# A two-layer trunk: the second down product by channel halves, x turned and normed in pieces, positions read as rows, sine's table first, ten idle products fewer

**Profile.** The page is one execution under the profiler, slowest core; times in us unless marked ns, Lnnn a source line. Parts: engine busy times, 40 slices in busy tenths (PEclk is TensorE's granted clock), DMA queues, the critical chain, the costliest instruction groups (busy, mean ns, idle before and its releaser), DMA issues.

```text
span 1407.1 us, 17624 instructions
## 1 busy us (share of the span) xinstructions
PE 1386.4 (99%) x7337; PEld 834.8 (59%) x7337; DVE 562.4 (40%) x886; ACT 365.3 (26%) x587; POOL 6.3 (0%) x36
## 2 busy tenths in 40 slices
PE   8999999999999999999999999999999999999996
PEld 7899888644454444444488988884444444444542
DVE  6796645532221222222278956454221222122223
ACT  6554442311111101111165553431110111111111
POOL 0000000000000000000000000000000000000000
PEclk9999999999999999999999999999999999999999
DMA  9655757999999999999955557589999999999995
GB/s 300 210 182 179 270 197 275 377 410 429 428 428 427 428 427 429 425 428 419 408 195 194 211 183 265 187 353 360 430 426 427 427 428 428 426 428 427 425 420 218
DMA packets 84035, 490.19 MB, mean 348 GB/s; under 512 B 10300, under 2 KB 13428, under 8 KB 53236
## 3 DMA queue, kind: packets, MB, share of 16 engines
q1 hardware_dynamic: 83584, 489.03, 86.4%
q10 hardware_dynamic: 372, 0.03, 0.0%
HBM read 487.99 MB, written 1.05 MB: 348 GB/s over the span
## 4 chain that ended last, share of the span: by engine, by line
PE 88%; DVE 8%; issue 2%; ACT 2%; DMA 0%; DVEq 0%; SPq 0%; ACTq 0%
PE psB L1784 32%; PE psC L1795 16%; PE psB L1483 12%; PE psA L1483 10%; PE psA L1773 9%; PE psA L1810 3%; DVE parts L1007 3%; PE psA L1811 2%; DVE score_work L1107 1%; DVE top L1106 1%; ACT parts L783 1%; PE psD L1840 1%; PE psA L1548 1%; PE psB L1509 0%; PE psD L1825 0%
## 5 line engine op out<-in xcount | busy, mean ns | idle before, releaser
L1784 PE MATMUL psB<-slots,uT 128*64 128x512 f32 x2048 | 458.8, 595 | 0.0
L1784 PEld LDWEIGHTS psB<-slots,uT 128*64 128x64 f32 x2048 | 141.2, 137 | 268.4 <-issue 265.6
L1795 PE MATMUL psC<-slots,ybT_plain 128*64 128x512 f32 x1024 | 226.8, 595 | 0.9 <-ACT ybT_plain L912 0.9
L1007 DVE TENSOR_TENSOR parts<-slots,parts 128x2048 fp32r<-128x2048 f32 (+1 forms) x80 | 177.6, 2249 | 72.7 <-ACT parts L783 72.1
L783 ACT ACTIVATE parts<-slots 128x2048 fp32r<-128x2048 f32 (+1 forms) x80 | 148.3, 1888 | 97.3 <-PE psB L1483 52.3
L1795 PEld LDWEIGHTS psC<-slots,ybT_plain 128*64 128x64 f32 x1024 | 70.7, 137 | 132.9 <-issue 127.8
L1343 DVE TENSOR_TENSOR x<-x,psA 128x1024 f32<-128x1024 f32 x62 | 75.7, 1221 | 175.5 <-PE psA L1811 175.5
L1483 PE MATMUL psB<-parts,hT_parts 128*128 128x512 f32 x448 | 139.0, 391 | 0.6 <-DVE tmp L1228 0.5
L890 ACT ACTIVATE rel_parts<-psC 128x512 fp32r<-128x512 f32 x62 | 37.0, 597 | 387.9 <-PE psC L1795 262.4
L1773 PEld LDWEIGHTS psA<-sel_mem,xn 128*128 128x128 f32 x1024 | 119.2, 192 | 24.8 <-issue 24.6
L1337 DVE TENSOR_TENSOR rel_parts<-psC,rel_parts 128x512 fp32r<-128x512 f32 x62 | 42.6, 688 | 214.4 <-ACT rel_parts L890 214.4
(11 more groups left out here) (312 smaller groups left out, 1240.6 us busy)
## 6 DMA issues: line engine op xcount, KB each, us to landing
slots<-in_expert_w_gate_dram SPq DMA_DIRECT2D x48, 2048.0 KB, 22.0
slots<-in_expert_w_up_dram SPq DMA_DIRECT2D x48, 2048.0 KB, 20.5
slots<-in_expert_w_down_dram SPq DMA_DIRECT2D x48, 2048.0 KB, 22.7
slots<-in_w_in_dram SPq DMA_DIRECT2D x56, 1024.0 KB, 5.2
slots<-in_expert_w_gate_dram SPq DMA_DIRECT2D x32, 1024.0 KB, 20.2
slots<-in_expert_w_up_dram SPq DMA_DIRECT2D x32, 1024.0 KB, 20.4
slots<-in_expert_w_down_dram SPq DMA_DIRECT2D x32, 1024.0 KB, 18.9
slots<-in_w_out_dram SPq DMA_DIRECT2D x8, 1024.0 KB, 5.0
```

What stands on the lines that cost most here:

```text
L1007: v.tensor_tensor(low_part, mix_slot(i), high_part, ALU.subtract).then_inc(low_dve, 1)
L1784: ins = te.matmul(psB[j * BLK:(j + 1) * BLK, o, :], xT[:, 4 * half + c, j * BLK:(j + 1) * BLK], w[:, c, :], start=half == 0 and c == 0, st ...
L1795: ins = te.matmul(psC[j * BLK:(j + 1) * BLK, n, :], hidT[:, 2 * k + c, j * BLK:(j + 1) * BLK], w[:, c, n * 512:(n + 1) * 512], start=k == ...
```

**Old kernel.**

| what | us |
|---|---|
| median of three runs | 1408.96 |
| the profiled execution's own time | 1408.86 |
| its span | 1407.1 |
| TensorE busy | 1386.4 |
| VectorE busy | 562.4 |
| ScalarE busy | 365.3 |
| TensorE waits for VectorE's low part of the down sum (line 1810), 2 times | 2.8 |
| TensorE waits for the rows of gains (line 1466) | 1.8 |
| TensorE waits for VectorE's addition to x (line 1524), once | 1.5 |
| TensorE waits for VectorE's low weights before the keys' group, at 33.71 us | 0.5 |
| idle products behind the router, layer 0: 30 records from 252.57 us | 3.59 |

**Reference program.**

```python
h = rms_norm(x, norm_mix_g[l])
x = x + token_mixers(h, positions, w_in[l], ...)     # one wide projection, three mixers, gates, w_out
h = rms_norm(x, norm_ffn_g[l])
x = x + hier_moe(h, ...)                             # best group of 4, then the best 2 of its 8 experts
...
return rms_norm(x, norm_final_g)

def expert_block(args):                              # 32 experts, width 512
    tok_b, e = args
    xb = xt[tok_b]
    hid = jax.nn.silu(xb @ w_gate[e]) * (xb @ w_up[e])
    return hid @ w_down[e]

def partial_rope(x, positions, rot_dim):             # sine and cosine of position * inv_freq
    ...
```

**Patch.**

- The down product runs over psC's bank (n) outside and the hidden chunk (c) inside; behind the lower 512 channels of the second part it raises `half_down`, and ScalarE rounds the lower half on that instead of on the pair's end.
- At a layer's start x's lower channels are turned as soon as they have been added to, the upper ones behind the second addition. In layer 0 the turn of the rows stands behind the first eight turns of x.
- Positions are loaded as two rows of 128 and turned by TensorE; before, 256 single numbers were loaded across partitions. The angles are computed ahead of the norm's other work on VectorE.
- ScalarE evaluates one sine first of all, and rounds the first weight tile behind the first piece of the turned x (layer 0 only).
- The last norm squares the lower channels ahead of the last addition's end; its second token tile is written and stored in two halves, from other memory.
- Idle products: 11 instead of 9 at the start (two more), 10 instead of 15 behind the router in both layers (ten fewer in all).

```diff
     HT_SLOT, LOW_SLOT = 18, 19
     FINAL_AT = 12
+    FINAL_PIECES = ((0, 0, D), (1, 0, 512), (1, 512, D))
     SLOT = 2048
...
         sel_plain = sel_mem[:, :].bitcast(F32).rearrange("p (t n) -> p t n", t=NT)
         gfin = in_ring("gfin", FINAL_AT, 0, [P, D])[:, :]
+        final_out = in_ring("final_out", FINAL_AT + 1, 0, [P, NT, D])[:, :, :]
         rstd_diag = ycT[:, 0, :].rearrange("p (t n) -> p t n", t=NT)
...
             sp.wait_ge(pair_freed, (end - 1) * STAGES + 1)
             sp.dma_start(gfin, norm_final_g.rearrange("(a d) -> a d", a=1).to_broadcast([P, D])).then_inc(gfin_landed, 16)
-            for t in range(NT):
-                sp.wait_ge(final_done, t + 1)
-                sp.dma_start(out[0, t * P:(t + 1) * P, :], xn[:, t * D:(t + 1) * D]).then_inc(out_stored, 16)
-            sp.wait_ge(out_stored, 16 * NT)
+            for i, (t, lo, hi) in enumerate(FINAL_PIECES):
+                sp.wait_ge(final_done, i + 1)
+                sp.dma_start(out[0, t * P:(t + 1) * P, lo:hi], final_out[:, t, lo:hi]).then_inc(out_stored, 16)
+            sp.wait_ge(out_stored, 16 * len(FINAL_PIECES))
         def router_loads(sp):
...
         def scalar_program(act):
             sc = nc.scalar
+            act.dma_start(pos_i, positions.rearrange("a (t p) -> (a t) p", p=P)).then_inc(pos_landed, 16)
             act.dma_start(rows[0:DEPTH * KC, :], norm_mix_g.rearrange("l (c p) -> (l c) p", p=P)).then_inc(rows_landed, 16)
             act.dma_start(rows[DEPTH * KC:FFN_COLS, :], conv_w.rearrange("l k (c p) -> (l k c) p", p=P)).then_inc(rows_landed, 16)
             act.dma_start(rows[FFN_COLS:, :], norm_ffn_g.rearrange("l (c p) -> (l c) p", p=P)).then_inc(rows_landed, 16)
-            with nc.allow_non_contiguous_dma(reason="256 positions"):
-                act.dma_start(pos_i[:, :], positions.rearrange("a (t p) -> p (a t)", p=P)).then_inc(pos_landed, 16)
+            act.wait_ge(ones_set, 1)
+            sc.activation(sine_first[:, :], ones[:, 0:1], ACT.Sin)
             def sqrt_table():
...
                     act.wait_ge(setup_done, 1)
                     for i in range(2):
-                        high(unit_slots(0)[i])
                         for b in (2 * i, 2 * i + 1):
+                            if b == (0 if l else 1):
+                                high(unit_slots(0)[0])
+                            if b == 2:
+                                high(unit_slots(0)[1])
                             act.wait_ge(hT_ps, l * 4 + b + 1)
                             even_bank((psC, psD)[i], b, hT_high, cols[:, l * KC:(l + 1) * KC])
...
                     if not gather_next:
                         turned_choice(g)
-                    act.wait_ge(pair_freed, g * STAGES + STAGES)
+                    act.wait_ge(half_down, g + 1)
                     y_rounded(g, 0, y_main)
...
                 with act.Fori(0, nc.s_assert_within(over_next - over + 1, 1, MAX_PAIRS - LAST)) as i:
                     pair(start + LAST + i, gather_next=False)
+                act.wait_ge(pair_freed, end * STAGES)
                 y_rounded(end - 1, 1, y_final)
             sqrt_table()
+            act.wait_ge(x_added, end * 2)
+            for t in range(NT):
+                ins = sc.activation(xn[:, t * D:t * D + 512], x[:, t, 0:512], ACT.Square, accum_out=ss[:, t:t + 1])
+            ins.then_inc(ss_act, 1)
             act.wait_ge(x_added, end * 2 + 1)
-            sc.activation(xn[:, 0:D], x[:, 0, :], ACT.Square, accum_out=ss[:, 0:1]).then_inc(ss_act, 1)
+            sc.activation(xn[:, 512:D], x[:, 0, 512:D], ACT.Square, accum_out=ss_upper[:, 0:1]).then_inc(ss_act, 1)
             act.wait_ge(inv_dve, 3 * DEPTH + 1)
             sc.activation(rstd[:, :], inv[:, :], ACT.Sqrt).then_inc(root, 1)
...
             v.tensor_copy(ones_r[:, :], ones[:, :])
             v.tensor_copy(ident_w[:, 0:P], ident[:, :])
+            dve.wait_ge(pos_landed, 16)
+            v.tensor_copy(pos_rows, pos_i).then_inc(pos_rows_dve, 1)
             dve.wait_ge(cols_ps, 1)
+            v.tensor_copy(pos_f[:, :], psD[:, 1, cols.shape[1]:cols.shape[1] + NT])
             v.tensor_copy(cols[:, :], psD[:, 1, 0:cols.shape[1]]).then_inc(setup_done, 1)
             dve.wait_ge(setup_done, 1)
             def angles():
-                dve.wait_ge(pos_landed, 16)
-
-                setup(v.tensor_copy(pos_f[:, :], pos_i[:, :]))
                 for t in range(NT):
                     ins = v.tensor_scalar(ang[:, 2, t, :], inv_freq[:, :], pos_f[:, t:t + 1], None, ALU.mult)
...
                 def mixing_norm():
+                    if l == 0:
+                        angles()
                     for b in range(4):
                         if b % 2 == 0:
...
                         ins.then_inc(hT_dve, 1)
                     low(*unit_slots(1))
-                    if l == 0:
-                        angles()
                     squares(0)
                     newton_step(l * 3 + 1, link, rstd_mix).then_inc(rstd_dve, 1)
...
                 dve.wait_ge(final_link, link_n[0])
-            last(v.tensor_tensor_reduce(xn[:, D:2 * D], x[:, 1, :], x[:, 1, :], 1.0, 0.0, ALU.mult, ALU.add, ss[:, 1:2]))
             dve.wait_ge(ss_act, 2 * DEPTH + 1)
-            variance(ss[:, :], 1.0 / D, last)
+            v.tensor_scalar(ss[:, :], ss[:, :], 1.0 / D, EPS, ALU.mult, ALU.add)
+            last(v.tensor_tensor_reduce(xn[:, D + 512:2 * D], x[:, 1, 512:D], x[:, 1, 512:D], 1.0, 0.0, ALU.mult, ALU.add, ss_upper[:, 1:2]))
+            dve.wait_ge(ss_act, 2 * DEPTH + 2)
+            last(v.scalar_tensor_tensor(var[:, :], ss_upper[:, :], 1.0 / D, ss[:, :], ALU.mult, ALU.add))
+            v.reciprocal(inv[:, :], var[:, :]).then_inc(inv_dve, 1)
             last(newton_step(3 * DEPTH + 1, last))
             dve.wait_ge(gfin_landed, 16)
-            for t in range(NT):
-                v.scalar_tensor_tensor(xn[:, t * D:(t + 1) * D], x[:, t, :], rstd[:, t:t + 1], gfin[:, :],
+            for t, lo, hi in FINAL_PIECES:
+                v.scalar_tensor_tensor(final_out[:, t, lo:hi], x[:, t, lo:hi], rstd[:, t:t + 1], gfin[:, lo:hi],
                                        ALU.mult, ALU.mult).then_inc(final_done, 1)
             te = nc.tensor
             pe.wait_ge(ones_set, 1)
-            for _ in range(9):
+            for _ in range(11):
                 te.matmul(psC[:, 0, 0:P], ones[:, :], ones[:, :], start=True, stop=True)
-            pe.wait_ge(consts, 3)
-            pe.wait_ge(rows_landed, 48)
             n_rows = rows.shape[0]
-            te.transpose(psD[:, 1, 0:n_rows], rows[:, :], ident[0:n_rows, 0:n_rows]).then_inc(cols_ps, 1)
+
+            def rows_turned():
+
+                pe.wait_ge(rows_landed, 48)
+                pe.wait_ge(pos_rows_dve, 1)
+                te.transpose(psD[:, 1, 0:n_rows], rows[:, :], ident[0:n_rows, 0:n_rows])
+                te.transpose(psD[:, 1, n_rows:n_rows + NT], pos_rows, ident[0:NT, 0:NT]).then_inc(cols_ps, 1)
+
             for l in range(DEPTH):
                 over = over_next if l else 0
...
                 def norm_transposes():
+                    pe.wait_ge(consts, 3)
                     pe.wait_ge(x_landed, 16 * NT)
-                    pe.wait_ge(x_added, done * 2 + 1)
                     for b in range(4):
+                        if b == 0 and l:
+                            pe.wait_ge(x_added, done * 2)
+                        if b == 2:
+                            pe.wait_ge(x_added, done * 2 + 1)
                         ps = (psC, psD)[b // 2]
+                        if l == 0 and b == 2:
+                            rows_turned()
                         if l == 0 and b == 3:
                             pe.wait_ge(setup_done, 1)
...
                 pe.wait_ge(routeT_dve, l + 1)
                 route(1, 1).then_inc(route_ps, 1)
-                spin(15)
+                spin(10)
                 pe.wait_ge(members, l + 1)
...
                     at = [expert_arrived(i, part_of(4 + k, j), tail) for j in range(QB)]
-                    for c in range(2):
-                        for n in range(2):
+                    for n in range(2):
+                        for c in range(2):
                             for j in range(QB):
                                 w = slot(at[j], SLOT).rearrange("p (c n) -> p c n", c=2)
                                 ins = te.matmul(psC[j * BLK:(j + 1) * BLK, n, :], hidT[:, 2 * k + c, j * BLK:(j + 1) * BLK],
                                                 w[:, c, n * 512:(n + 1) * 512], start=k == 0 and c == 0, stop=k == 1 and c == 1)
+                        if k == 1 and n == 0:
+                            ins.then_inc(half_down, 1)
                     ins.then_inc(pair_freed, 1)
```

More of the change, by code:

```diff
@@ L185, in build_trunk @@
     DVE_MIX = 120
-    TRIG_READY = 11
+    TRIG_READY = 10
     with ExitStack() as ctx:
@@ L254, in build_trunk @@
         rstd_row = early_tile("rstd_row", [P, S])
```

(7 more changed lines are left out.)

**Effect.** The edit hardly moved the run time (-0.30%).

The changed kernel takes 1405.11 us in the median of ten runs (1403.20 to 1406.36), the kernel before 1408.72 us in ten runs beside it (1408.32 to 1410.54). The ratio is 0.9970, with a 95% interval of 0.9961 to 0.9978: 3.6 us faster. The profiled execution of the changed kernel took 1406.03 us, its span is 1404.3 us, 2.8 us under the span before. It was one of the slower of the ten, 0.9 us above the median, so the traces show less of a gain than the medians do.

What follows compares the result with a forecast made beforehand. TensorE was taken to set the pace nearly everywhere (busy 1386.4 of 1407.1 us), so only three places could pay: 2.2 + 1.2 + 1.6 = 5.0 us off 1409.0, so 1404.0 us, range 1402.0 to 1406.6.

Steps and rivals of the forecast that it cites:

- The start: Start of the kernel: x turned first, sine table already loaded, angles off VectorE's path; 2.2 us saved, within 1.0 to 3.3.
- the table load and x's turn: Start: turning x first, with the sine table already loaded, lets the first product start about 1.2 us earlier.
- some of TensorE's rate: Start: first 16 products took 4.66 us against 2.63 us in layer 1; some of that 2.0 us may come back.
- a wait of 0.5 us before the keys' group: Start: moving the angles off VectorE's path to the norm should remove this 0.5 us wait.
- Between the layers: Between the layers: half the down product ready 1.7 us sooner moves VectorE's work up by one addition; 1.2 us saved.
- x's lower channels, turned beside VectorE's second addition: Between the layers: this turning runs beside the second addition; named within the 1.2 us, no size of its own.
- The end: End: scatter's 1.42 us wait goes (1.2 us), less squaring (about 0.3 us), smaller last store (0.1 us); together 1.6 us.
- the last store: End of the kernel: a smaller last store may save 0.1 us; the normed output costs the same 2.48 us.
- The ten idle products: Behind the router: without them TensorE waits about 1.2 us in each layer for the same result; worth nothing.
- the forecast's own strongest way to a slower kernel: Shorter idle run slows gathers and first expert products, rows' turn delays ScalarE: about 6 us lost, 1410 us; slower 0.02.
- The order of products inside the pairs: Expert pairs: new order of the second down product keeps the count, its early half sum was not waited for; no gain.

**Why the prediction was right in its sum, and where its steps missed.**

The forecast was 1404.0 us, 5.0 us faster, within 1402.0 to 1406.6 us; measured were 1405.11 us, 3.6 us faster. Direction and range held. The main cause of the outcome is that the waits at three places (the start, behind each layer's last pair, the last norm) went, worth 3.0 + 1.9 + 1.4 = 6.3 us in the trace, while ten idle products fewer behind the router lost up to 3.2 us of it (with 15 put back the median fell by 1.6 us): behind the gap that they leave, the gathers ran in part at half clock. That the sum came out close is partly luck: the gains were put 1.3 us too low and the loss was left out, and the two errors work against each other.

**The start was put at 2.2 us and gave 3.0 us.** The forecast gave 1.2 us for the first product's earlier start, by the table load and x's turn, and some of TensorE's rate. The first product came 1.5 us sooner, the first group ran 0.9 us shorter (the first 16 products 3.12 us instead of 4.66 us), and a wait of 0.5 us before the keys' group went, as forecast. The reasons were misjudged: without the early sine the second group of the projection's products still started at 18.76 us (18.64 us with it), with the gains' rows turned ahead of x at 18.98 us, with nine idle products at the start at 18.73 us. Two executions with the same start differed by 0.6 us at this mark (18.64 and 19.20 us), so none of these shifts counts. No one of the three parts carries the gain alone. Left over are the new order of ScalarE's first work (x's turned channels ahead of the first weight tile) and the earlier angles, which were not undone; and as the parts were undone one at a time, two of them may each cover for the other. The table load is such a case: with x's copy first and no early sine, the 1.28 us load runs at 7.04 us, ahead of the gains that the copy waits for anyway. So the early sine is not needed in the new order; what it would be worth in the old one, and what carries the start's gain, stays open. The rate's part is not steady either: with 15 idle products back and the same start, the first 16 products took 3.95 us, and the lead at the keys' group was 0.4 us smaller. The Trainium skill, page "ScalarE: Activation LUTs", section "What ACT_TABLE_LOAD costs", measures about 1283 ns for the load; the traces here agree with 1.28 us. Its section "Table sets: the hidden batching unit" says that cheap functions such as copies lie in every set; the trace agrees, as after the early sine the copies at 8.15 us ran with no further load.

**Between the layers 1.2 us were forecast, 1.9 us measured.** The early half of the down product is worth 1.1 us there, close to the forecast: with the old order put back, the stretch from the last down product to the second group grew by that, from 19.3 to 20.4 us, with the delays by late loads taken out of both. The forecast named x's lower channels, turned beside VectorE's second addition, but gave them no time of their own. They are worth the other 0.8 us: the stretch took 21.23 us before the change (714.63 - 693.40). Eight of the sixteen records of x's turn no longer stand between the second addition and the first product, which now comes 0.9 us behind that addition instead of 1.8 us.

**The end was put at 1.6 us and gave 1.4 us.** 1.3 us are the early half (1.33 us with the old order put back). The last addition ends 1.1 us sooner, counted from the last down product, and from there to the start of the last scaling it is 0.4 us shorter (2.33 instead of 2.74 us) by the squares. With the old down order that part was only 0.2 us shorter, so half of it needs the early half too. Then 0.1 us go back: the last store was to save 0.1 us, but 1 MB ran out at about 400 GB/s without a gap in both kernels, so its end does not seem to hang on the size of the last piece.

**The ten idle products were put at nothing, and this step failed.** The forecast said that TensorE would only wait, 1.2 us in each layer, and that gaps of 1.4 us elsewhere did not slow what followed. The wait came as said (1.4 and 1.5 us), but the granted clock fell to a mean of 0.68 in the gathers behind it, and 32 records took 5.43 and 5.41 us instead of 3.81 and 3.84 us in the two layers. With 15 idle products put back into the changed kernel they took 3.81 and 3.84 us again at a granted clock of 1.00; with 10 put into the kernel before and nothing else changed they took 5.43 and 5.47 us, and that kernel took 1411.37 us against 1408.70 us. This was the forecast's own strongest way to a slower kernel; its size was about half of the 6 us that it named (which counted a delay at the start too), as the low clock ended within the gathers and the first expert products ran at full rate. Where the inference went wrong: two gaps of 1.4 and 1.5 us between the layers, with a few scatters between them, had full rate behind them (16 products in 2.63 us), and that was taken for a property of gaps of this length. The Trainium skill, page "TensorE: Matmul & The Clock Gate", section "Part 1: The HAM clock gate", says that a gate passes TensorE's clock at half or full rate by how busy the engine has been of late, and that the watch over this runs free of the kernel. The first agrees with the two experiments (0.68 with the gap, 1.00 without). By the second the same gap could cost differently from place to place and from run to run. The gaps between the layers did no harm, and the medians moved by 1.6 us and 2.7 us where the traces show 3.2 us, which would fit; but all four stretches of gathers profiled behind the shorter idle run took 5.41 to 5.47 us. No run here shows the watch itself.

**The order of products inside the pairs was put at nothing, rightly:** the 1024 down records sum to 226.8 us before and 226.9 us after.

**What stays open** is how often the clock falls. Putting 15 idle products back moved the changed kernel's median by 1.6 us, half of the 3.2 us that the gathers cost in its trace. Its ten runs span 3.2 us (1403.20 to 1406.36), which is two times 1.6 us, but only one of them was profiled.

**What to carry to other kernels.**

An idle product is not free time to be cut: ahead of a stage that TensorE bounds, look at the granted clock and the length of the same records behind the gap before and after, and take one gap's harmlessness for no other. Hand out the part of a result that ends last in line only where something waits for it, which here was behind each layer's last pair (1.1 and 1.3 us) and in none of the pairs before. Where a store already runs without a gap in its rate, as here at about 400 GB/s, do not expect a smaller last piece to end it sooner. Where two edits can hide the same delay, undo them together as well as one by one.

**What the runs showed that was not expected.**

The granted clock fell also where TensorE had not been idle: with the down product in its old order, 30 records of idle products in a row took 4.84 us instead of 3.59 us, at a granted clock of 0.50 from 250 to 252 us; no gap stands in the timeline of the 10 us before. At the start, in the kernel before, the records of x's turn took 1.97 us for eight where the changed kernel took 1.06 us, yet the windows show a granted clock of 1.00 for both; there the durations, not that column, tell the rate:

```profile
7.35 1.97 PE L1524 MATMUL psC<-ident,x 128*128 128x128 f32 x8
```

The loads of the experts are close behind TensorE. In three of the experiments' profiles TensorE waited 0.4 to 0.9 us for a down tile in a layer's last pair, in those of before and after not at all. Here are those waits of the kernel before with 10 idle products, and of the one with nine at the start:

```profile
PE psC L1795 <- DMA slots<-in_expert_w_down_dram: 0.9, 1, 0.9
```

```profile
PE psC L1825 <- DMA slots<-in_expert_w_down_dram: 0.4, 1, 0.4
```

So a lead won ahead of the expert stage can be given back in part behind it.
